# Hybrid encoder block with routed experts: lane marks on GpSimd, gathers that index from the table, an earlier gate product in block 1, and the last norm inside the experts' block

**Trace summary.** How to read it: one execution, slowest core, us unless ns; L and a number is a source line. 1 busy time by engine, 2 the same in 40 slices (tenths; PEclk the granted TensorE clock), 3 DMA queues, 4 the chain that set the end, 5 groups by cost and what they waited for, 6 DMA issues and landing times. The chain is left out here.

```text
span 2207.7 us, 34744 instructions
## 1 busy us (share of the span) xinstructions
PE 2062.6 (93%) x10014; PEld 1660.2 (75%) x10015; DVE 1307.8 (59%) x1853; ACT 951.1 (43%) x1161; POOL 490.3 (22%) x535
## 2 busy tenths in 40 slices
PE   7999799999999999999999999769999999999980
PEld 6998577788877778888777888647887888888770
DVE  4440366533566653346665334568886758899855
ACT  3111233344324334432333443026775647777644
POOL 0000433200013430002230000212432324444324
PEclk9999899999999999999999999859999999999995
DMA  7331544422434442243333223159989869999846
GB/s 254 144 134 48 165 142 138 163 100 97 158 140 140 147 145 90 100 153 142 128 120 116 90 100 119 77 210 336 373 318 355 296 236 376 373 379 381 312 172 236
DMA packets 103514, 425.14 MB, mean 193 GB/s; under 512 B 23792, under 2 KB 25296, under 8 KB 77856
## 3 DMA queue, kind: packets, MB, share of 16 engines
q1 hardware_dynamic: 65824, 335.23, 40.8%
q0 software_dynamic: 33600, 75.40, 11.7%
q10 hardware_dynamic: 4032, 13.80, 1.6%
HBM read 391.02 MB, written 47.28 MB: 199 GB/s over the span
## 5 line engine op out<-in xcount | busy, mean ns | idle before, releaser
L1683 DVE TENSOR_TENSOR e_lo<-e_raw,e_hi 128x2048 fp32r<-128x2048 f32 x192 | 433.5, 2285 | 92.4 <-ACT e_hi L1627 86.1
L1627 ACT ACTIVATE e_hi<-e_raw 128x2048 fp32r<-128x2048 f32 x192 | 361.9, 1917 | 98.7 <-issue 74.1
L1100 PE MATMUL bank<-x_hi,w_hi 128*128 128x512 f32 x960 | 390.9, 407 | 7.2 <-DVEq L871 4.4
L1102 PE MATMUL bank<-x_hi,w_lo 128*128 128x512 f32 x960 | 376.3, 392 | 0.0
L1101 PE MATMUL bank<-x_lo,w_hi 128*128 128x512 f32 x960 | 375.9, 392 | 0.0
L876 DVE TENSOR_TENSOR w_lo<-w_raw,w_hi 128x1024 fp32r<-128x1024 f32 (+1 forms) x166 | 193.9, 1168 | 296.0 <-ACT w_hi L724 295.7
L1755 PE MATMUL e_ps<-e_hi,e_x_hi 128*128 128x512 f32 x576 | 233.6, 405 | 5.8 <-DVE e_x_lo L1690 5.6
L1100 PEld LDWEIGHTS bank<-x_hi,w_hi 128*128 128x128 f32 x960 | 181.1, 189 | 75.7 <-issue 32.4
L1756 PE MATMUL e_ps<-e_lo,e_x_hi 128*128 128x512 f32 x576 | 229.7, 399 | 0.0
L1757 PE MATMUL e_ps<-e_hi,e_x_lo 128*128 128x512 f32 x576 | 229.4, 398 | 0.0
L724 ACT ACTIVATE w_hi<-w_raw 128x1024 fp32r<-128x1024 f32 (+1 forms) x166 | 165.0, 994 | 106.3 <-PE bank L1102 83.0
(11 more groups left out here) (274 smaller groups left out, 3567.5 us busy)
## 6 DMA issues: line engine op xcount, KB each, us to landing
e_raw<-in_w_e_gate SPq DMA_DIRECT2D x64, 1024.0 KB, 9.5
e_raw<-in_w_e_up SPq DMA_DIRECT2D x64, 1024.0 KB, 10.0
e_raw<-in_w_e_down SPq DMA_DIRECT2D x64, 1024.0 KB, 10.9
w_raw<-in_w_cxb SPq DMA_DIRECT2D x72, 512.0 KB, 4.1
w_raw<-in_w_gates SPq DMA_DIRECT2D x72, 512.0 KB, 3.2
qkv_edge_w<-in_w_edge SPq DMA_DIRECT2D x8, 1024.0 KB, 6.4
val<-v_rows POOLq DMA_DIRECT2D x112, 64.0 KB, 2.6
bias<-in_score_bias POOLq DMA_DIRECT2D x16, 416.0 KB, 4.1
```

Source lines behind the costliest of these rows:

```text
L1100: pe.matmul(ps, w_hi[:, half % 2, w], hi, start=start, stop=False)
L1102: return pe.matmul(ps, w_lo[:, half % 2, w], hi, start=False, stop=stop)
L1627: act.activation(hi[:, slot, :], raw[:, slot, :], ACT.Copy).then_inc(hi_ok[part], 1)
L1683: dve.tensor_tensor(lo[:, slot, :], raw[:, slot, :], hi[:, slot, :].bitcast(F32), ALU.subtract)\
```

**Timings so far.**

| what | value |
|---|---|
| median of 3 runs | 2208.2 us (2206.78 to 2211.48) |
| the profiled execution | 2209.56 us, span 2207.7 us |
| TensorE busy in the span | 2062.6 us (93%) |
| VectorE, ScalarE, GpSimd busy | 59%, 43%, 22% |
| routing, the mark rounds | from about 1445 to 1463 us of the span |
| experts | from about 1464 to 2159 us |
| last norm | from about 2167 us to the end |
| TensorE busy from 1510 to 1600 us | 90.00 of 90 us, granted clock 1.00 |
| TensorE busy from 1600 to 2140 us | 537.58 of 540 us, granted clock 1.00 |

**Computes.**

```python
def _hier_moe(x, ...):
    lg = xf @ w_router_group;  grp = argmax(lg);  pg_sel = softmax(lg)[grp]
    le_sel = (xf @ w_router_expert) of the group
    top_v, top_i = lax.top_k(le_sel, 2)
    gate = pg_sel * softmax(top_v)
    expert = grp * 8 + top_i
    # tokens sorted by expert, each expert's rows padded to blocks of 128
    xb = x_pad[buf_tok].reshape(n_blocks, 128, D_MODEL)
    def block_fn(args):
        xblk, e = args
        h = jax.nn.silu(xblk @ w_e_gate[e]) * (xblk @ w_e_up[e])
        return h @ w_e_down[e]
    yb = block_fn over the blocks, times buf_gate
    y = jax.ops.segment_sum(yb, buf_tok)
...
h = LN1(ALPHA * x + Mixer(x));  x = LN2(ALPHA * h + HierMoE(h))
```

**Change tried.** GpSimd writes the lane marks of the 24 rounds, and TensorE waits for both engines. The first three gathers read their indices from the table instead of from a copied column. In block 1 VectorE multiplies block 0's gate by its up product ahead of the three low parts of block 1's weights; before it did so behind them. TensorE's gate product waits for the second half of the low part of the rows only at its second chunk. `combine` is no longer a program block: its instructions stand behind the loop in `experts`, its tiles lie in the place of the weights' high and low parts and of the raw weights, and SyncE waits for the last scatters by itself.

```diff
 route, GpSimd:
+            pool.wait_ge(owner_ok, 1)
+            for g in range(NP):
+                pool.wait_ge(hots_used, g + 1)
+                pool.tensor_scalar(at_lane[:, g % MARKS, :], lane[:, :], part_f[:, 0, g:g + 1], None, ALU.is_equal)\
+                    .then_inc(lane_ok, 1)
 route, VectorE:
             for g in range(NP):
                 dve.wait_ge(hots_used, g + 1)
-                dve.tensor_scalar(at_lane[:, g % MARKS, :], lane[:, :], part_f[:, 0, g:g + 1], None, ALU.is_equal)
 route, TensorE:
                 pe.wait_ge(hots_ok, g + 1)
+                pe.wait_ge(lane_ok, g + 1)
 experts:
-        hi, lo = sb("e_hi", [P, GU + DN, 2048], F32R), sb("e_lo", [P, GU + DN, 2048], F32R)
+        with ExitStack() as weights:
+            hi, lo = (weights.enter_context(nc.sbuf_tensor(n, [P, GU + DN, 2048], F32R)) for n in ("e_hi", "e_lo"))
+        acc, res = sb("c_acc", [P, NSUB, D]), sb("c_res", [P, NSUB, D])
+        junk = raw[:, 0:2, :].rearrange("p c n -> p (c n)").rearrange("p (t n) -> p t n", t=4)
...
 experts, SyncE, behind the loop:
+            n = sp.value_load(r["used"][0:1, 0:1], min_val=1, max_val=NBLK - 1)
+            sp.wait_ge(y_out[0], (n + 1) // 2 * 16 + 16)
+            sp.wait_ge(y_out[1], n // 2 * 16 + 16)
+            for t in range(NSUB):
+                sp.dma_start(acc[:, t, :], acc_rows[t * P:(t + 1) * P, :]).then_inc(rows_in[t][0], 16)
+            for t in range(NSUB):
+                sp.wait_ge(done, t + 1)
+                sp.dma_start(out[t * P:(t + 1) * P, :], res[:, t, :]).then_inc(stored, 16)
+            sp.wait_ge(stored, NSUB * 16)
 experts, GpSimd, gather:
-                pool.tensor_copy(index[:, s:s + 1], r["table"][:, bass.ds(b, 1)]).then_inc(index_ok, 1)
-                pool.wait_ge(x_lo_ok[0], 1)
-                pool.wait_ge(index_ok, copied)
+                at = r["table"][:, b:b + 1] if isinstance(b, int) else index[:, s:s + 1]
+                if not isinstance(b, int):
+                    pool.tensor_copy(index[:, s:s + 1], r["table"][:, bass.ds(b, 1)]).then_inc(index_ok, 1)
+                    pool.wait_ge(x_lo_ok[0], 1)
+                    pool.wait_ge(index_ok, copied)
 experts, VectorE, gate_up:
+                if isinstance(b, int) and b > 0:
+                    hidden(b - 1)
                 with dve.If(plan(dve, "fresh", b, 1) > 0):
                     v = plan(dve, "visit", b)
                     for c, slot in chunks(0)[:3]:
                         low(b, v, 0, c, slot)
-                    if not isinstance(b, int) or b > 0:
+                    if not isinstance(b, int):
                         hidden(b - 1)
                     x_low(b)
                     low(b, v, 0, *chunks(0)[3])
 experts, TensorE, gate_up:
                 pe.wait_ge(x_lo_ok[0], b + 2)
-                pe.wait_ge(x_lo_ok[1], b + 2)
...
                 for c, slot in chunks(0):
+                    if c == 1:
+                        pe.wait_ge(x_lo_ok[1], b + 2)
 combine's GpSimd, ScalarE and VectorE parts: as before, now behind the loop in experts
-def combine(nc, acc_rows, ahead, out):
...
-            combine(nc, acc_rows, ahead, out)
```

More of the change, by code:

```diff
@@ L1324, in route @@
         hots_used = sem("hots_used")
+        lane_ok = sem("lane_ok")
         step = sem("route_step")
@@ L1496, in _, with experts @@
                 pe.wait_ge(hots_ok, g + 1)
+                pe.wait_ge(lane_ok, g + 1)
                 pe.matmul(table_ps[:, 0:2 * NPLAN], at_lane[:, g % MARKS, :], at_block[:, g % MARKS, :],
                           start=(g == 0), stop=(g == NP - 1)).then_inc(hots_used, 1)
-def experts(nc, a, h_rows, acc_rows, ident, r, raw, raw_in, ahead):
+def experts(nc, a, h_rows, acc_rows, ident, r, raw, raw_in, ahead, out):
     with ExitStack() as ctx:
@@ L1536, in experts @@
         y_ok = [sem("e_y0_ok"), sem("e_y1_ok")]
+        with ExitStack() as weights:
+            hi, lo = (weights.enter_context(nc.sbuf_tensor(n, [P, GU + DN, 2048], F32R)) for n in ("e_hi", "e_lo"))
+        acc, res = sb("c_acc", [P, NSUB, D]), sb("c_res", [P, NSUB, D])
+        junk = raw[:, 0:2, :].rearrange("p c n -> p (c n)").rearrange("p (t n) -> p t n", t=4)
+        sums, nmean, squares, var, rstd = (sb(f"c_{n}", [P, NSUB]) for n in ("sums", "nmean", "squares", "var", "rstd"))
+        quarter, neg_half = sb("c_quarter", [P, 1]), sb("c_neg_half", [P, 1])
+        const_ok = sem("c_const_ok")
+        rows_in = [sem(f"c_rows_in{t}") for t in range(8)]
+        rows_in = [(rows_in[t], 16) if t < 4 else (rows_in[2 + t // 2], 32) for t in range(NSUB)]
+        sum_ok = sem("c_sum_ok")
+        mean_ok = sem("c_mean_ok")
+        square_ok = sem("c_square_ok")
+        eps_ok = sem("c_eps_ok")
+        rstd_ok = sem("c_rstd_ok")
+        gain_ok = sem("c_gain_ok")
+        done = sem("c_done")
+        stored = sem("c_stored")
         block = ctx.enter_context(nc.Block())
@@ L1577, in _ @@
                 pool.sem_inc(s, 1)
+            pool.memset(quarter[:, :], -0.25).then_inc(const_ok, 1)
             def gather(b, i, s):
-                copied, turned, last = pool.to_reg(b + 1), pool.to_reg(b), pool.to_reg(i * 16 + 16)
+                if not isinstance(b, int):
+                    copied = pool.to_reg(b - 2)
+                turned, last = pool.to_reg(b), pool.to_reg(i * 16 + 16)
                 pool.wait_ge(x_lo_ok[0], 1)
@@ L1585, in gather @@
                     pool.wait_ge(xg_in[s], last)
-                pool.tensor_copy(index[:, s:s + 1], r["table"][:, bass.ds(b, 1)]).then_inc(index_ok, 1)
-                pool.wait_ge(x_lo_ok[0], 1)
-                pool.wait_ge(index_ok, copied)
+                at = r["table"][:, b:b + 1] if isinstance(b, int) else index[:, s:s + 1]
[3 more added lines that the diff above has]
+                    pool.wait_ge(index_ok, copied)
                 pool.indirect_dma_start(out=xg[:, s, :], out_offset=None, in_=h_rows,
-                                        in_offset=bass.IndirectOffsetOnAxis(ap=index[:, s:s + 1], axis=0),
+                                        in_offset=bass.IndirectOffsetOnAxis(ap=at, axis=0),
                                         bounds_check=NTOK - 1, oob_is_err=False)\
@@ L1620, in _ @@
             pool.wait_ge(xg_in[1], (n + 3) // 2 * 16 + 16)
+            pool.tensor_tensor(neg_half[:, :], quarter[:, :], quarter[:, :], ALU.add).then_inc(const_ok, 1)
+            pool.wait_ge(const_ok, 2)
+            for t in range(NSUB):
+                pool.wait_ge(square_ok, t + 1)
+                pool.tensor_scalar(var[:, t:t + 1], squares[:, t:t + 1], 1.0 / D, EPS / ALPHA ** 2, ALU.mult, ALU.add)\
+                    .then_inc(eps_ok, 1)
+                pool.wait_ge(eps_ok, t + 1)
+                pool.tensor_tensor(rstd[:, t:t + 1], var[:, t:t + 1], neg_half[:, :], ALU.pow).then_inc(rstd_ok, 1)
         @block.scalar
@@ L1673, in _, with total, squared @@
             rounds(act, body)
+            def total(t):
+                act.wait_ge(*rows_in[t])
+                if t > 1:
+                    act.wait_ge(sum_ok, t - 1)
+                act.activation(junk[:, t % 2, :], acc[:, t, :], ACT.Copy, accum_out=sums[:, t:t + 1]).then_inc(sum_ok, 1)
+            def squared(t):
+                act.wait_ge(mean_ok, t + 1)
+                if t > 1:
+                    act.wait_ge(square_ok, t - 1)
+                act.activation(junk[:, 2 + t % 2, :], acc[:, t, :], ACT.Square, bias=nmean[:, t:t + 1],
+                               accum_out=squares[:, t:t + 1]).then_inc(square_ok, 1)
+            total(0)
+            for t in range(NSUB):
+                if t < NSUB - 1:
+                    total(t + 1)
+                squared(t)
         @block.vector
@@ L1736, in _, with mean, gain, offset @@
             rounds(dve, body)
+            ln_g, ln_b = ahead["ln_g"], ahead["ln_b"]
+            dve.wait_ge(ahead["ln_in"], 32)
+            def mean(t):
+                dve.wait_ge(sum_ok, t + 1)
+                dve.tensor_scalar(nmean[:, t:t + 1], sums[:, t:t + 1], -1.0 / D, None, ALU.mult).then_inc(mean_ok, 1)
+            def gain(t):
+                dve.wait_ge(mean_ok, t + 1)
+                dve.scalar_tensor_tensor(res[:, t, :], acc[:, t, :], nmean[:, t:t + 1], ln_g[:, :],
+                                         ALU.add, ALU.mult).then_inc(gain_ok, 1)
+            def offset(t):
+                dve.wait_ge(gain_ok, t + 1)
+                dve.wait_ge(rstd_ok, t + 1)
+                dve.scalar_tensor_tensor(res[:, t, :], res[:, t, :], rstd[:, t:t + 1], ln_b[:, :],
+                                         ALU.mult, ALU.add).then_inc(done, 1)
+            mean(0)
+            for t in range(NSUB):
+                if t < NSUB - 1:
+                    mean(t + 1)
+                gain(t)
+                if t:
+                    offset(t - 1)
+            offset(NSUB - 1)
         @block.tensor
@@ L1933, in encoder @@
             route(nc, a, logits, ident, r, raw, raw_in, ahead)
```

(3 more changed lines are left out.)

**Forecast.** The prediction took TensorE to bound the experts' stage, with the last norm following in series. Its terms, -3.3 (mark rounds) + 1.2 (first blocks) - 8 (norm), summed to -10.1 us, so 2198 us, range 2193 to 2204.

**After the run.** The kernel needs nearly the same time, 0.47% less.

| | before | after |
|---|---|---|
| median of 5 runs, us | 2208.66 (2206.78 to 2211.48) | 2198.58 (2197.25 to 2200.47) |
| ratio | | 0.9953, 95% interval 0.9938 to 0.9967 |
| span of the profiled execution, us | 2207.7 | 2198.9 |

The changed kernel is 10.1 us (0.47%) faster. The two traces divide as follows. Each step is the distance between two events read from both; "table" is the start of the write of the table, "load" the issue of the first accumulator load.

A forecast was written before the change was run, and what follows sets the result against it.

The forecast's parts named there:

- the mark rounds: 24 lane-mark rounds in the routing: without VectorE's lane mark, TensorE's weight loads become the floor, 15.36 to 12.03 us, 3.3 us less.
- the first blocks: Start of the experts, blocks 0 and 1: block 1's gate about 1.8 us later, net of the split wait 1.2 us lost.
- the norm: Last norm after the experts: SyncE issues the first accumulator load when the last scatter lands, up to 9.1 us, 8 taken.
- the barrier with skipped rounds: Between experts and last norm: other engines' empty rounds may still hold the norm a little, so 8 of 9.1 us taken.
- if GpSimd keeps up: Condition on the 24 mark rounds: the 3.3 us gain holds only if GpSimd writes its lane marks fast enough.
- The forecast's way to be slower: Mark rounds: busy VectorE holds GpSimd up, 24 marks take 29.5 instead of 15.4 us, total about 2215 us; slower 0.04.
- The first gathers: Start of block 0: gathers come about a microsecond earlier, but x_low waits for VectorE's three low parts, so nothing ends earlier.
- the split wait: Block 0's first gate: TensorE starts after one half of x_low, 0.6 us earlier.
- The gate product's early place: Block 1: low parts wait behind block 0's gate product, delaying x_low and TensorE's gate about 1.8 us, net 1.2 us.
- the forecast's premise: Experts' stage: TensorE hardly idles after the first blocks, so time won or lost in routing and first two blocks carries through.

**Why the prediction was right on the total and wrong in three steps.**

The forecast was 2198 us in a range of 2193 to 2204, the measured time 2198.58 us, down from 2208.66. The total agrees because errors cancel. The forecast summed three terms to -10.1 us: -3.3 for the mark rounds, +1.2 for the first blocks, -8 for the norm. In the traces these places made -1.7, +1.6 (2.26 lost less 0.66 gained) and -6.6 (-8.36 and -0.32, with 2.04 given back at the end), together -6.7 us. A gain of 3.9 us in the long run of blocks, which was not foreseen, filled the gap. That the total came out within a microsecond is luck.

**The main cause: the last norm no longer waits for the end of the experts' block.** The forecast said that the accumulator load would follow the landing of the last scatter and took 8 us for it. The load moved 8.36 us closer to the last scatter, and 2.0 us of that were given back at the end. With the norm alone put back into a block of its own the kernel took 2205.89 us, by the ratios 5.5 us more than the changed kernel and by the traces 6.3 us. So this is the largest part of the 10.1 us. The forecast's size was too large by some 2 us, and its reason was incomplete. Behind the landing there was not only the barrier with skipped rounds: GpSimd's closing drain alone took 6.18 us. This drain was not removed. It now stands at the end of the program, where it starts with GpSimd's last operation (7.73 us in all) and outlasts the last store by 2.0 us. Its length was 6.2 us in the block with the gathers and scatters that GpSimd issues; in a block for the norm alone the drain lasted 1.59 us, the time of the operation under it.

**The lane marks: right direction, half the size.** The forecast took TensorE's 12.0 us of weight loads as the floor of the 24 rounds and 3.3 us as the gain. The rounds got 1.67 us shorter. The step that failed is "if GpSimd keeps up": a lane mark takes GpSimd 0.58 us, 13.99 us for 24, hardly less than the 0.64 us that VectorE took for a whole round. No run moved the marks alone, but the rounds took 17.31 us in every trace with the marks on GpSimd and 18.97 or 18.98 us in every trace without. The forecast's way to be slower was that a busy VectorE holds GpSimd up, as it read from an operation of 1.23 us on one column in the mixer, so that 24 marks take 29.5 us. They took 13.99 us: the first mark, ahead of VectorE's first block mark, took 0.61 us up to the next one, and the marks beside block marks took 0.58 us. The Trainium skill, "SBUF — State Buffer", section "Who interferes with whom", says that a VectorE instruction with at most one SBUF input, outside its two-port modes, does not contend with GpSimd. VectorE's block marks read one tile (beside the 1.23 us operation it read two), and the trace agrees as far as it goes: 0.58 us beside them is no more than 0.61 us ahead of them. But VectorE ran short casts and a scan during the first mark, so no mark stands beside an idle VectorE, and whether the block marks ran outside the two-port modes no run here shows.

**The first gathers and the split wait: as forecast.** The earlier gathers ended nothing earlier, since the low part of the rows waited for VectorE's three low parts (it started 10.8 us after the table in both traces). The split wait let block 0's first product start 0.66 us earlier; 0.6 were forecast.

**The gate product's early place: right sign, too small.** The forecast was that TensorE's gate product of block 1 would start 1.8 us later, 1.2 net of the split wait. It took the 1.8 us from the 2.2 us by which the low parts of block 1's weights had begun ahead of the end of block 0's products; no row turns the one into the other. The traces show 2.26 us, 1.6 net, up to the first product of block 1. With the gate product alone put back the kernel took 2195.44 us, a ratio of 0.9931 (0.9915 to 0.9948) against 0.9953 (0.9938 to 0.9967); those intervals overlap. In its trace block 1's first product came 2.9 us sooner and the last result 3.5 us sooner, counted from the table. A term was missing from the sum. VectorE reads two entries of the plan and branches between the gate product and the low parts; that showed as 1.21 us of idle time, where before it lay under TensorE's work. (Its row names a high part of ScalarE's as the releaser, but the first of these had ended at 1486.7 us, 4 us earlier; VectorE's sequencer shows the two reads, 0.31 and 0.30 us, in the gap.) TensorE's clock is no such term: in the first 10 us from block 1's first product on it was 0.69, and 0.70 in the kernel before. With the product put back it was 0.90, an estimated 2 us. How much of that belongs to the early place is not settled: with the norm in its own block, where the early gate product was kept and TensorE idled ahead of block 1 as long (7.86 us), it was 0.85.

**The step that was absent: the tiles' places.** The forecast dealt with waits and stages, and read the new allocation as a matter of space. It moved the weights' high and low parts from 96 to 160 bytes behind a multiple of 2048 bytes, and 160 is where the rows' and hidden rows' parts already began. The other differences between the two kernels do not touch these matmuls. With the new offset the 2592 matmuls of the experts come every 227 instead of 233 ns (means of 227.7 and 233.4 ns in the two traces). The kernel before with nothing but this offset changed took 0.9983 (0.9972 to 0.9994) of its time; with nothing but the order of the tiles changed, 0.9982 (0.9972 to 0.9991); the changed kernel with the old offset went back to 233 ns and 0.9966 (0.9954 to 0.9977). So some 3 to 4 us of the 10.1 come from there.

The faster matmuls could have brought more: 5.7 ns for each of 2592 is 14.8 us. Most of that is lost to the weights. The stages of the changed kernel, with the columns PE, PEld, DVE, ACT, POOL busy, granted clock, DMA share and GB/s, show where:

```profile
1530.00:1600.00 70.00, 69.97 (x330) 57.45 (x329) 63.85 (x44) 53.01 (x44) 26.67 (x16) 1.00 1.00 380
2000.00:2100.00 100.00, 96.05 (x448) 77.96 (x446) 82.01 (x58) 69.16 (x57) 41.97 (x22) 1.00 0.92 342
```

The same stretches of the kernel before:

```profile
1530.00:1600.00 70.00, 70.00 (x321) 56.58 (x320) 62.59 (x44) 51.98 (x44) 27.32 (x16) 1.00 0.99 377
2000.00:2100.00 100.00, 99.30 (x460) 80.43 (x459) 84.46 (x58) 70.94 (x58) 39.62 (x22) 1.00 0.93 344
```

Early, TensorE does 330 matmuls in 70 us instead of 321. Late, it is covered for 96.05 instead of 99.30 of 100 us and does fewer. There the time from one block's result to the next rises from 18.0 to some 19 us in the changed kernel (18.2 before). The chain that ended last in the changed kernel passes through the loads of the weights (`e_raw<-in_w_e_up`):

```profile
PE 23%; DMA 4%; ACT 2%; issue 1%; DVE 1%; POOL 1%; ACTq 0%; POOLq 0%; DVEq 0%; SPq 0%
PE e_ps L1853 7%; PE e_ps L1855 7%; PE e_ps L1854 7%; DMA e_raw<-in_w_e_up 4%; ACT e_hi L1676 1%; PE e_ps L1845 1%; DVE e_lo L1751 1%; PE e_ps L1872 1%; POOL c_rstd L1669 1%; POOL c_var L1666 0%; ACTq L1566 0%; DMA acc_rows<-e_y,e_out_index 0%; DMA c_acc<-acc_rows 0%; ACT e_raw L1734 0%; ACT e_raw L1728 0%
```

In the changed kernel with the old offset, at 233 ns, that chain holds no load of weights. So the forecast's premise, that TensorE bounds the experts and what is won early carries to the end, holds only while the weights arrive in time: where the loads have no slack left, a faster matmul turns into a wait.

**What to carry to other kernels.**

When a stage is moved into the block before it, look at what stands between the blocks by rows, the closing drain of GpSimd included: it can be hidden, and it comes back where the block now ends. A change of the allocation is a change of the kernel: compare the pace of untouched matmuls in the two traces before the gain is put down to the moved work. And before an operation is moved ahead of others on an in-order engine, ask which of the two results the bounding engine needs next; here it needed the one that was pushed back.

**What the runs showed of the hardware that was not expected.**

- Matmuls of 512 columns, each with a new stationary tile, came every 227 ns at full clock where the tiles of both operands began at the same offset within 2048 bytes, and every 233 ns where the moving one's tile began 64 bytes lower; with it 64 bytes higher the three lines took 226, 229 and 231 ns. The untouched mixer agrees: its products with both operands at one offset take 227 ns and its output products, with operands at different ones, 231 to 237 ns. The stationary tiles of successive products begin 512 bytes apart while the moving ones begin 2048 bytes apart, and all four took the same 227 ns (or 233 ns), so offsets that differ by 512 bytes made no difference; smaller periods were not tried. One early product of equal offsets ran at 232 ns, so the offset is not the only thing that sets the pace. The Trainium skill, "TensorE: Matmul & The Clock Gate", section "Wait — 56ns, not 53.3ns?", gives 215.7 ns from start to start for 512 columns at the full clock; no stretch of these traces was as fast.
- GpSimd's drain at the end of a block in which it had issued gathers and scatters took 6.18 and 6.19 us though the transfers had landed; in a block without such transfers 1.59 us, which the operation under it explains. It is not the same wherever GpSimd issues transfers: in the kernel before it took 4.37 us at the end of the mixer, whose loads from GpSimd are plain ones, and 0.38 us at the end of the routing, which has four of those. What sets it was not tried.
- A lane mark of 128 by 128 took 0.58 us on GpSimd; on VectorE its record was 0.27 us.
